# Token-tile order at both ends, separate banks and moved activations in a two-block transformer kernel

## The diff under test

The first item's products for token tile 0 go between the first two blocks of input transposes, ScalarE runs a small activation first, and GpSimd's loads wait for the first weights. In the last product, the final two items run tile by tile, and the closing norm and store go by tile. The down products' items change their sizes, and the narrow up chunk goes first. The first block's small gates use fewer transposes and apply the norm and the bias on VectorE. Delta scores and the two compression products get own banks per tile or product. The cross attention's softmax is in one slot and its output product waits per head. The merge accumulators are emptied by a plain copy, and the sigmoids run in the next stage. The attention output product lets a slot's steps go ahead of its first evacuation. Some slots and semaphores move with this.

```diff
...
         ("co", 4, [4], CH),
-        ("up_a", 11, four, CH), ("down_a", 4, split_counts(22, 8), CH),
-        ("up_b", 10, four, CH), ("up_t", 1, four, CH // 2), ("down_b", 4, split_counts(21, 8), CH),
+        ("up_a", 11, four, CH), ("down_a", 4, [3, 3, 3, 2, 3, 2, 3, 3], CH),
+        ("up_t", 1, four, CH // 2), ("up_b", 10, four, CH), ("down_b", 4, [3, 3, 3, 2, 2, 3, 2, 3], CH),
...
-            def pe_item(self, e, n, j, first):
+            def pe_item(self, e, n, j, first, tiles=None):
+                tiles = self.tiles if tiles is None else tiles
                 hi, lo = self.lhs
                 last = self.ipc - 1
                 K = sum(self.kts)
@@ -299,15 +298,17 @@
                 if first and j in self.lhs_wait:
                     self.lhs_wait[j](e)
                 if first and self.hidden_from is not None:
-                    base, tiles = self.hidden_from
-                    e.wait_ge(ep_lo, base - (-sum(self.kts[:j + 1]) // tiles))
-                for t in self.tiles:
+                    base, per, chunks = self.hidden_from
+                    e.wait_ge(ep_lo, base + min(-(-sum(self.kts[:j + 1]) // per), chunks))
+                for t in tiles:
                     if j == 0 and not (first and self.c == 0):
                         e.wait_ge(evac[t], self.c + n)
                     for k in range(self.kts[j]):
-                        if t == self.tiles[0] and k == -(-self.kts[j] // 2):
+                        if t == tiles[0] and k == -(-self.kts[j] // 2):
                             e.wait_ge(lo_ready, i * 2 + 2)
                         kt = sum(self.kts[:j]) + k
+                        if first and self.tile_wait and t == self.tiles[0]:
+                            self.tile_wait(e, kt)
...
                     if k == "pe":
-                        g.pe_item(e, n, j, n == 0)
+                        if g.by_tile and n == g.n - 1 and j >= g.ipc - SPL:
+                            if j == g.ipc - SPL:
+                                for t in range(TT):
+                                    for jj in range(j, g.ipc):
+                                        g.pe_item(e, n, jj, n == 0, (t,))
+                        else:
+                            g.pe_item(e, n, j, n == 0, (1,) if g.begun and q == 0 else None)
...
+                        if g.late_out and done < len(slots) and slots[done] <= q:
+                            next(work)
+                            done += 1
...
         def first_pool(e):
+            e.wait_ge(raw_ready[0], 16)
             for i in range(2):
                 load(e, "toe_tables", tw[i], t_in[f"onehot{i}"])
                 load(e, "toe_tables", trel[i], t_in[f"rel{i}"])
                 load(e, "toe_tables", tadd[i], t_in[f"toe_add{i}"])
             load(e, "small1", w_s1, t_in["w_small1"])
             load(e, "small1", w_g2, t_in["c_gate_w2"])
-            load(e, "small1", gb, t_in["c_gate_b"])
+            load(e, "small1", gb, t_in["c_gate_b"].to_broadcast([P, C_KW]))
             load(e, "small1", fb, t_in["f_bias"].to_broadcast([P, B_H]))
-            load(e, "small1", tri[:], t_in["tri"])
+            e.wait_ge(raw_ready[1], 16)
+            load(e, "tri", tri[:], t_in["tri"])
...
         def start_pe(e):
             got(e, "constants", 2)
             mix_turn(0)(e)
+            win.pe_item(e, 0, 0, True, (0,))
             mix_turn(1)(e)
 
         def start_dve(e):
@@ -1198,6 +1209,7 @@
 
         def start_act(e):
             got(e, "constants", 2)
+            act_.activation(st[:, 126:127], ident[:, 0:1], ACT.Copy)
             for c in range(2):
...
             e.wait_ge(s1_colc, 1)
+            got(e, "small1", 4)
             for t in range(TT):
-                mm = pe_.matmul(wk[4][:, S + t * 24:S + (t + 1) * 24], cols1[:, t * P:(t + 1) * P], ident[0:24, 0:24],
-                                start=True, stop=True, is_transpose=True)
-            mm.then_inc(s1_mm, 1)
-            yield
-            e.wait_ge(s1_row, 1)
+                pe_.matmul(wk[4][:, S + t * 24:S + (t + 1) * 24], cols1[:, t * P:(t + 1) * P], ident[0:24, 0:24],
+                           start=True, stop=True, is_transpose=True)
             for t in range(TT):
-                mm = pe_.matmul(wk[5][0:C_R, t * P:(t + 1) * P], srow[:, t * 24 + 8:t * 24 + 24], ident[:],
-                                start=True, stop=True, is_transpose=True)
-            mm.then_inc(s1_tr, 1)
-            yield
-            e.wait_ge(s1_gl, 1)
-            got(e, "small1", 5)
-            for t in range(TT):
-                pe_.matmul(wk[t][:, 0:C_KW], glt[:, t * P:(t + 1) * P], w_g2, start=True, stop=False)
-                mm = pe_.matmul(wk[t][:, 0:C_KW], ones[0:1, :], gb, start=False, stop=True)
+                mm = pe_.matmul(wk[t][:, 0:C_KW], cols1[0:C_R, t * P:(t + 1) * P], w_g2, start=True, stop=True)
             mm.then_inc(s1_la, 1)
...
-        ckv_v = Gemm("ckv_v", lhs, 0, *rows_to(kvr[:, :, CH:2 * CH], norm=mem_n.norm))
+        ckv_v = Gemm("ckv_v", lhs, 0, None, rows_to(kvr[:, :, CH:2 * CH], norm=mem_n.norm)[1])
...
-                yield
-                ckv_v.out_act(e, 0, (0,))
                 copy(e, 0)
                 exponents(e, 3)
                 even(e, 2)
                 even(e, 3)
+                yield
...
-        co.lhs_wait = {0: lambda e: e.wait_ge(o_lo, att_x.lows + X_H)}
+        co.tile_wait = lambda e, kt: e.wait_ge(o_lo, att_x.lows + kt + 1)
...
-            g.hidden_from = (hidden.epi.base, tiles)
+            g.hidden_from = (hidden.epi.base, tiles, hidden.n)
             return g
         hidden = up("up_a", "conv", 0, 0, 2, ACT.Copy, norm=ffn, first=True)
         down_a = down("down_a", hidden, 2)
         hidden.hand_epilogue_to(down_a)
         stages.append(down_a)
+        up_t = up("up_t", "conv", 20, 42, 1, ACT.Copy, CH // 2, norm=ffn)
         hidden = up("up_b", "conv", 0, 22, 2, ACT.Copy, norm=ffn)
-        up_t = up("up_t", "conv", 20, 42, 1, ACT.Copy, CH // 2, norm=ffn)
-        hidden.hand_epilogue_to(up_t)
+        up_t.hand_epilogue_to(hidden)
         down_b = down("down_b", hidden, 2)
-        up_t.hand_epilogue_to(down_b)
+        hidden.hand_epilogue_to(down_b)
...
                 if t == 0:
-                    e.sem_inc(evac[0], 1)
+                    e.sem_inc(evac[1 - k], 1)
                 else:
-                    dve_.tensor_copy(hc[:, k, :], acc[1][0:30, 0:CHID]).then_inc(evac[1], 1)
+                    dve_.tensor_copy(hc[:, k, :], acc[k][0:30, 0:CHID]).then_inc(evac[k], 1)
             g = Compress(name, (flat_hi, flat_lo), k * FW, None, ed)
-            g.tiles = range(1, 2)
+            g.tiles = range(k, k + 1)
...
-                if p == CONV:
+                if p in (1, 3):
                     chunk_out(e, z, 1)
-                    act_.activation(z_rows, z_rows, ACT.Silu)
+                    z_t = z_rows[:, p // 2, :]
+                    act_.activation(z_t, z_t, ACT.Silu)
                 yield
...
+            grown, scored, gram = (1, 2), (4, 0), (5, 3)
 
             def pe(e):
 
                 for t in range(TT):
                     for j, h in enumerate(hs):
-                        mm = pe_.matmul(bank4[2 * t][:, j, :], ident[0:8, h:h + 1].to_broadcast([8, P]),
+                        mm = pe_.matmul(bank4[grown[t]][:, j, :], ident[0:8, h:h + 1].to_broadcast([8, P]),
                                         gtt[:, t * P:(t + 1) * P], start=True, stop=True)
                     mm.then_inc(d_e, 1)
                 yield
+                if b:
+                    for k in ("act", "dve"):
+                        e.wait_ge(*second.done(k, W_ST0))
                 for t in range(TT):
                     for o in range(2):
-                        if o == 0:
-                            bk = bank4[4]
-                            if t:
-                                e.wait_ge(d_at, z2 + t)
-                        else:
-                            bk = bank4[5]
-                            if t:
-                                e.wait_ge(d_l, z2 + t)
+                        bk = bank4[(scored, gram)[o][t]]
                         for j, h in enumerate(hs):
                             mm = pe_.matmul(bk[:, j, :], k_t(h, t), (q_t, k_t)[o](h, t), start=True, stop=True)
                         mm.then_inc(d_qk, 1)
@@ -2629,7 +2628,7 @@
                 for t in range(TT):
                     e.wait_ge(d_l, z2 + t + 1)
                     for j in range(4):
-                        mm = pe_.matmul(bank4[2 * t][:, j, :], LT[t][:, j, :], ident[:], start=True, stop=True,
+                        mm = pe_.matmul(bank4[grown[t]][:, j, :], LT[t][:, j, :], ident[:], start=True, stop=True,
                                         is_transpose=True)
...
             act_.activation(x[:, t, 1024 + (n % 2) * CH:1024 + (n % 2 + 1) * CH], acc[t][:],
-                            ACT.Sigmoid, scale=ln1.norm.inv(t)).then_inc(evac[t], 1)
```

(156 more changed lines are left out.)

17 lines of the change are left out of this document (7 added, 10 removed).

## What the kernel has to compute

```python
def first_block(x, mem, ...):
    mem_n = rms_norm(mem, mem_norm)
    for l in range(DEPTH):  # DEPTH = 1
        x = x + hybrid_mixer(rms_norm(x, norm_mix[l]), ...)   # dilated, forgetting and gated linear attention
        x = x + memory_cross_attention(rms_norm(x, norm_cross[l]), mem_n, w_cq[l], w_ckv[l], w_co[l])
        x = x + conv_ffn(rms_norm(x, norm_ffn[l]), w_up[l], conv_w[l], conv_b[l], w_down[l])
    return rms_norm(x, norm_final)

def hybrid_layer(x, ...):                                     # the second block
    proj = rms_norm_2(x, ln1_w) @ w_in
    ...
    o_a = nsa_attention(nsa_q, nsa_kv, nsa_gate, ...)         # compressed, selected and window attention
    o_b = gated_deltanet(gdn_qkv, gdn_z, gdn_a, gdn_b, ...)   # gated delta rule in chunks
    g_a, g_b = jnp.split(jax.nn.sigmoid(merge), 2, axis=-1)
    x = x + (g_a * (o_a @ w_pa) + g_b * (o_b @ w_pb)) @ w_o
    h = rms_norm_2(x, ln2_w)
    return x + jnp.square(jax.nn.relu(h @ w_up)) @ w_down     # then a last rms_norm_2
```

## The kernel as it stood

| | |
|---|---|
| median of 3 runs (lowest to highest) | 2899.52 us (2897.71 to 2906.18) |
| profiled execution, its own time | 2906.37 us |
| its span | 2904.5 us |
| TensorE matmuls busy | 2840.6 us (98%), 13669 instructions |
| VectorE busy | 1628.0 us (56%) |
| ScalarE busy | 1394.2 us (48%) |
| mean granted TensorE clock | 0.993 of full |
| DMA | 518.87 MB, mean 179 GB/s |

### One profiled run, no edit

One profiled execution on the slowest core, in us unless ns is written; L12 is line 12 of the kernel. 1 busy time (PEld: TensorE's weight loads), 2 busy tenths in 40 slices (PEclk: granted clock), 3 DMA queues, 4 the chain that ended last, 5 costly groups with the idle time before them and its releaser, 6 DMA issues.

```text
span 2904.5 us, 36379 instructions
## 1 busy us (share of the span) xinstructions
PE 2840.6 (98%) x13669; PEld 2358.3 (81%) x13669; DVE 1628.0 (56%) x2165; ACT 1394.2 (48%) x2016; POOL 54.3 (2%) x97
## 2 busy tenths in 40 slices
PE   8999999999999999999999999999999999999998
PEld 6787778888887888878888877988888888888886
DVE  4565656465554455555566677566655444444454
ACT  4445446565653444454555466344444443344433
POOL 1001000000000000000010000000000000000000
PEclk9999999999999999999999999999999999999999
DMA  7345434455545555455474444335555555555553
GB/s 269 138 160 192 163 136 166 160 190 187 188 159 190 201 188 188 151 187 204 161 284 149 145 145 162 129 116 228 185 189 188 183 197 198 188 188 188 188 189 130
DMA packets 78599, 518.87 MB, mean 179 GB/s; under 512 B 9608, under 2 KB 9824, under 8 KB 24208
## 3 DMA queue, kind: packets, MB, share of 16 engines
q1 hardware_dynamic: 71616, 487.73, 48.3%
q0 software_dynamic: 6864, 29.51, 2.9%
HBM read 508.78 MB, written 12.35 MB: 179 GB/s over the span
## 4 chain that ended last, share of the span: by engine, by line
PE 92%; DVE 3%; ACT 2%; issue 1%; DVEq 1%; DMA 1%; ACTq 0%; SPq 0%
PE acc L315 27%; PE acc L317 27%; PE acc L316 27%; DVE w_lo L217 1%; PE wk L843 1%; PE wk L1960 1%; PE wk L874 1%; ACT w_hi L211 1%; PE wk L2651 1%; PE wk L2642 1%; PE wk L695 1%; PE wk L2649 1%; PE wk L575 1%; PE wk L857 0%; DMA x<-in_x 0%
## 5 line engine op out<-in xcount | busy, mean ns | idle before, releaser
L217 DVE TENSOR_TENSOR w_lo<-w_raw,w_hi 128x1024 fp32r<-128x1024 f32 x968 | 1093.0, 1171 | 916.5 <-ACT w_hi L211 915.2
L211 ACT ACTIVATE w_hi<-w_raw 128x1024 fp32r<-128x1024 f32 x968 | 932.6, 1011 | 1050.7 <-PE acc L317 1038.1
L315 PE MATMUL acc<-w_hi,h_hi 128*128 128x512 f32 (+1 forms) x2336 | 924.8, 396 | 9.1 <-ACT x L2798 4.8
L317 PE MATMUL acc<-w_hi,h_lo 128*128 128x512 f32 (+1 forms) x2336 | 909.1, 389 | 0.0
L316 PE MATMUL acc<-w_lo,h_hi 128*128 128x512 f32 (+1 forms) x2336 | 908.5, 389 | 0.0
L315 PEld LDWEIGHTS acc<-w_hi,h_hi 128*128 128x128 f32 x2336 | 440.6, 189 | 103.4 <-DVE w_lo L217 6.9
L317 PEld LDWEIGHTS acc<-w_hi,h_lo 128*128 128x128 f32 x2336 | 440.0, 188 | 92.0
L316 PEld LDWEIGHTS acc<-w_lo,h_hi 128*128 128x128 f32 x2336 | 440.9, 189 | 86.2
L315 PE MATMUL acc<-w_hi,f_hi 128*128 128x512 f32 x856 | 334.4, 391 | 6.1 <-DVE x L373 6.1
L317 PE MATMUL acc<-w_hi,f_lo 128*128 128x512 f32 x856 | 333.1, 389 | 0.0
L316 PE MATMUL acc<-w_lo,f_hi 128*128 128x512 f32 x856 | 333.1, 389 | 0.0
(11 more groups left out here) (421 smaller groups left out, 2276.1 us busy)
## 6 DMA issues: line engine op xcount, KB each, us to landing
w_raw<-in_w_up_a SPq DMA_DIRECT2D x76, 1024.0 KB, 4.8
w_raw<-in_w_up_b SPq DMA_DIRECT2D x72, 1024.0 KB, 4.8
w_raw<-in_w_win SPq DMA_DIRECT2D x68, 1024.0 KB, 4.8
w_raw<-in_w_merge SPq DMA_DIRECT2D x32, 1024.0 KB, 4.8
w_raw<-in_w_down_a SPq DMA_DIRECT2D x32, 1024.0 KB, 4.8
w_raw<-in_w_down_b SPq DMA_DIRECT2D x32, 1024.0 KB, 4.8
w_raw<-in_w_win2g SPq DMA_DIRECT2D x24, 1024.0 KB, 4.8
w_raw<-in_w_down_a SPq DMA_DIRECT2D x24, 768.0 KB, 4.2
```

The source lines that it names most:

```text
L211: act_.activation(w_hi[:, s % SPL, a:b], w_raw[:, s % RAW, a:b], ACT.Copy).then_inc(hi_ready, 1)
L217: dve_.tensor_tensor(w_lo[:, s % SPL, a:b], w_raw[:, s % RAW, a:b], w_hi[:, s % SPL, a:b].bitcast(F32), ALU.subtract).then_inc(lo_ready, 1)
L315: pe_.matmul(o, xh, wh, start=kt == 0, stop=False)
L317: mm = pe_.matmul(o, xl, wh, start=False, stop=kt == K - 1)
```

## Measured

Run time went down by 1.8%.

The changed kernel took 2848.75 us (median of 4 runs, 2848.26 to 2850.92), beside 2901.27 us for the kernel before on the same chip: a ratio of 0.9819 with a 95% interval of 0.9802 to 0.9836, or 52.5 us off.

What follows compares the result with a forecast made beforehand. TensorE was taken to set the pace, busy 2840.6 of 2904.5 us, leaving about 64 us idle to win. Waits won summed to 24 us off 2899.5, or 2875.5 us; predicted 2876 us, range 2864 to 2890 us.

Steps and rivals of the forecast that it cites:

- busy time of TensorE: Whole kernel: next to no matrix work taken out; dropped gate products about even out waits that move rather than go.
- the four large waits: TensorE's waits: input x 4.5 us won, addition into x 6 us, merge sigmoid 4.5 us, delta scores 2.5 us.
- all smaller waits together: First-block gates, cross softmax and compression: 4 us taken of the 64 us of TensorE idle time.
- behind the last matmul: Squares of 1.34 us and scaling of 1.02 us each about halved, tile 0 finishing earlier: 2.5 us won with the addition.
- The merge wait: First merge accumulator: the 4.8 us wait for the emptying sigmoid nearly goes with a plain copy, 4.5 us won.
- a wait of 9.3 us: Down products, 8 waits for the addition into x: three-tile items ending each chunk give VectorE time, about 6 us won.
- The delta scores: Delta scores: own banks for both tiles take most of their 3.4 us wait, 2.5 us won.
- the first product's start: Kernel start: token tile 0 between the transpose blocks moves it from 17.23 to near 13 us, about 4.5 us won.
- Give-back: Moved sigmoids and larger up epilogue delay weight splits, stalling TensorE; with new waits about 2902 us; chance slower 0.02.

## Review

### Why the prediction named the right side and half of the size

The forecast was 2876 us, a gain of about 24 us; the kernel took 2848.75 us, a gain of 52.5 us (ratio 0.9819, 0.9802 to 0.9836).

**The main cause.** TensorE set the pace, and the change took away two thirds of its waits inside the kernel (51.4 us listed before, 17.2 after): its idle time fell from 63.9 to 25.7 us, by 38.2 us. The two largest parts were shown on the chip. With the old slots of the convolution's steps, the undivided silu of the gate rows and the sigmoid at the merge evacuation put back, the kernel took 2861.09 us, 12.3 us more. With the old item sizes of the two down products it took 2859.10 us, 10.4 us more. Shared banks for the delta scores were worth 4.9 us (2853.64 us), the old chain of small gates 4.4 us (2853.14 us), and the flag that lets slot steps go ahead of an evacuation 3.1 us (2851.86 us). These five make 35.1 us of the 52.5; by their traces some 7 us of that are stretches at half clock, the rest nearly all waits. By the traces alone the start gave 3.1 us, the end 3.9 us and the compression 3.4 us (its 26.2 us became 22.8 us), and the cross attention took 1.7 us away. Some 9 us are left that no run isolates; effects put back singly need not add up.

**The steps that failed.** The forecast took idle time to be all that reordering can win, counted 24 us of it and put the busy time of TensorE at nothing. Between the two traces, which differ by 57.4 us, both gave more:

| term | forecast | between the traces |
|---|---|---|
| the four large waits (input x, addition into x, merge, delta scores) | 17.5 | 23.5 |
| all smaller waits together | 4 | 10.7 |
| behind the last matmul | 2.5 | 3.9 |
| busy time of TensorE | 0 | 19.2 |

**The small waits were mis-sized.** The list of TensorE's waits before summed to 51.4 us, of which the four large rows were 31.2 us; the other 20.2 us stood in 15 rows of 2.5 us and less, and fell to about 9.5 us, with a new wait of 3.1 us at the start counted in. The change aimed at many of them one by one, and the forecast gave them 4 us together.

**The clock was left out.** The forecast put no price on the clock, though the mean of 0.993 was known. In that trace some 31 us were at half clock, which is 1.2 GHz where 2.4 GHz is full: 15 us lost. After, it was 3.4 us. That is 13.6 of the 19.2 us of busy time; the old small gates cost 1.8 us more of it when put back, and the rest is not accounted for. By the mean clock of all runs (mostly 0.996 before, 0.998 to 0.999 after) the clock's usual part is an estimated 6 us, about a ninth of the gain. The Trainium skill, "TensorE: Matmul & The Clock Gate", section "HAM oscillation — how this bites in real kernels", says that a TensorE that waits for data falls back to the low clock and starts the next work slowly. The traces agree for the longest wait: where the 4.8 us wait at the merge was put back, half clock lasted 6.8 us from 2.0 us before that wait's end. They don't make a rule of it: the 2.7 us wait of the cross attention was followed by 3.4 us at half clock in five traces and by full clock in two with the same wait, and stretches of 3.4 us came in four kernels with no listed wait ahead of them, just behind a sequence of sixteen small matmuls. So which change brought the clock up stays open.

**The merge wait: the releaser was right, the reason wrong.** The forecast gave 4.5 us to the sigmoid, as the instruction named in the wait. With the sigmoid alone put back the kernel took 2850.66 us, 1.9 us more, and the wait of 4.8 us did not return; 4.4 us lay between the evacuations of the two token tiles on ScalarE, as in the changed kernel. It returned with the silu over 2048 columns (1.90 us) and the old slots beside it: then 9.5 us lay between the two evacuations. What the wait named was the last link of a row, and the 4.5 us came, but not from the plain copy alone. How much the silu and its slots do without the sigmoid no run shows. Of that row two links are table loads of 1.28 us. The Trainium skill, "ScalarE: Activation LUTs", section "What ACT_TABLE_LOAD costs", gives about 1283 ns for the load, which the trace confirms, and a drain on top to about 2.66 us, which it does not: the activation started 1.29 us after the load began (1698.49 to 1699.78 us).

**The down products were sized too low.** 6 us were forecast of a wait of 9.3 us, on the guess that a longer last item would help partly. The wait fell to 0.2 us; the old sizes alone cost 10.4 us, by the trace 8.6 us in the two down products and 1.5 us in a half-clock stretch further on.

**The delta scores too.** 2.5 us were forecast, and with shared banks put back the kernel took 4.9 us more. The waits that returned are 3.5 us of this; they stood in the list before as two rows, 3.4 and 0.6 us, of which only one was priced. About 1.7 us is a half-clock stretch ahead of those waits.

**The start and the end were about right.** 4.5 us were forecast for the first product's start, and it came 4.7 us earlier, but the lead was 3.1 us two items on. The second block of transposes now stands inside the first item (1.0 us, 17.82 to 18.80), and twelve of the first matmuls start 0.43 us apart and not 0.23, where before it was ten; the granted clock reads 1.00 there in both traces. So the number forecast was right for the start, and for the kernel it was high. At the end 2.5 us were forecast and 3.9 us came, as the chain behind the last matmul shrank from 12.2 to 8.3 us.

**Give-back was expected where there was little.** Moved sigmoids and a larger handed-on epilogue were to cost something, in the worst case so much as to give 2902 us; in the trace the stage with the moved sigmoids shows one wait of 0.3 us. The one loss seen is the cross attention, whose softmax in one slot ends with a 2.7 us wait where 2.5 us of waits were before: 1.7 us of lead lost, which is what the 3.4 us at half clock behind that wait cost in this trace.

### What to carry to other kernels

When one engine is busy 98% of the span, add up its whole list of waits before pricing a change that touches many places: here the rows of 2.5 us and less held 20.2 of 51.4 us. For a wait at an evacuation, read all that the evacuating engine does between the two evacuations, not only the instruction named, and undo the links together as well as singly. Read the granted clock by stretches, and in several runs, before any of a gain is put down to it.

### What the runs showed of the hardware that was not expected

The clock of a kernel is not the same in every execution: the kernel before had a mean of 0.996 in most runs and 0.993 in one of 2905.18 us, and four of its times spread over 8.5 us (2897.71 to 2906.18), while four of the changed kernel, at 0.998 to 0.999, spread over 2.7 us. Waits of up to 1.6 us at the edges of the down products' chunks, eight of them, were followed by no half-clock stretch; they cost only themselves. And the clock fell without a wait: each kernel has two sequences of sixteen matmuls that use 8 rows (2.05 us a sequence), and of the sixteen sequences in the eight traces four were followed within some 1 us by 3.4 us at half clock, while the other twelve were not. The kernel before had 6.8 us at half clock from 69.3 us, within eight gate matmuls of 16 and 1 rows, where no wait stands either; with that chain put back the clock stayed full there. What decides between the two outcomes is not shown.
